# Sums of squares in a two-block model: VectorE adds the two squared tiles of a pair before TensorE multiplies with ones

### What does this kernel compute?

```python
def _rmsnorm(x, g):
    xf = x.astype(jnp.float32)
    y = xf * lax.rsqrt(jnp.mean(xf * xf, axis=-1, keepdims=True) + EPS)
    return (y * g.astype(jnp.float32)).astype(x.dtype)
...
# cross attention, per head of width 256
qn = _rmsnorm(q, gq)
kn = _rmsnorm(mk, gk)
...
# mLSTM, per head of width 256
hm = _rmsnorm(hm, ml_norm_g[l].reshape(ML_HEADS, 1, ML_HD))
y_ml = (_merge_heads(hm) * jax.nn.sigmoid(ml_o.astype(jnp.float32))).astype(dt)
...
# model norms of width 1024
u = _rmsnorm(x, g_mlp[l]) @ w_ff1[l]
...
h = h + rmsnorm(mixed, norm_mix_post_w[layer])
f = rmsnorm(h, norm_ffn_pre_w[layer])
f = jnp.square(jax.nn.relu(f @ w_up[layer])) @ w_down[layer]
h = h + rmsnorm(f, norm_ffn_post_w[layer])
```

### What was edited?

In cross attention, in the mLSTM and in five model norms, VectorE adds the second squared tile of each pair onto the first, in place, and TensorE multiplies only the sum with ones. The sums of squares of the Mamba mixer and of the two input norms are as before. In the mLSTM loop the sums move from between the two halves of unit `o` to behind the whole unit; VectorE's new addition stands between the division and the convolution.

```diff
             def cross(i, j):
+                if j is not None:
+                    dve.wait_ge(S("c_sq"), j + 1)
+                    tt(c_sq[:, 0:4:2], c_sq[:, 0:4:2], c_sq[:, 1:4:2], ALU.add).then_inc(S("c_pair"), 1)
                 split()
...
+            def mlstm_pair(j):
+
+                dve.wait_ge(S("m_sq"), j + 1)
+                tt(m_sq[:, 0], m_sq[:, 0], m_sq[:, 1], ALU.add).then_inc(S("m_pair"), 1)
...
                 mlstm_divide(i - 1)
+                mlstm_pair(i - 1)
                 mlstm_conv(i)
                 mlstm_scale(i - 1)
...
             mlstm_divide(3)
+            mlstm_pair(3)
             gated("gx", 2, True)
...
+            def pair(n, b):
+
+                sq = cells(SQ, KT, T)
+                dve.wait_ge(S("n_sq"), 4 * n + b + 1)
+                tt(sq[:, 2 * b], sq[:, 2 * b], sq[:, 2 * b + 1], ALU.add).then_inc(S("n_pair"), 1)
...
                     if g is not None:
                         lower(dst, g, b, 0)
+                    pair(n, b)
...
                         last = tt(d, d, v, ALU.add) if add else V.tensor_copy(d, v)
                         last.then_inc(S(f"deep{c % 2}"), 1)
+                        pair(n, c)
...
                 added("norm_mix_post_w_2", b, 4).then_inc(S("r_post"), 1)
                 if b > 0:
                     lower(res, "norm_ffn_pre_w_2", b - 1, 2)
+                    pair(3, b - 1)
             lower(res, "norm_ffn_pre_w_2", 3, 2)
+            pair(3, 3)
             split()
...
             def cross_sums(j):
 
-                pe.wait_ge(S("c_sq"), j + 1)
-                for n in range(4):
-                    last = mm(bank(3, 2, T)[:, n // 2], ones, c_sq[:, n], n % 2 == 0, n % 2 == 1)
+                pe.wait_ge(S("c_pair"), j + 1)
+                for n in range(2):
+                    last = mm(bank(3, 2, T)[:, n], ones, c_sq[:, 2 * n])
                 last.then_inc(S("c_ss"), 1)
...
             def mlstm_sums(j):
 
-                pe.wait_ge(S("m_sq"), j + 1)
-                for d in range(2):
-                    last = mm(bank(6, T), ones, m_sq[:, d], d == 0, d == 1)
-                last.then_inc(S("m_ss"), 1)
+                pe.wait_ge(S("m_pair"), j + 1)
+                mm(bank(6, T), ones, m_sq[:, 0]).then_inc(S("m_ss"), 1)
...
                 half(v, 1, H0, TOK)
-                half(o, 0, H0)
+                unit(o, H0)
                 mlstm_sums(i - 1)
-                half(o, 1, H0)
...
             def norm(n, b):
 
-                pe.wait_ge(S("n_sq"), 4 * n + b + 1)
-                for k in (2 * b, 2 * b + 1):
-                    last = mm(bank(7, T), ones, cells(SQ, KT, T)[:, k], k == 0, k == KT - 1)
+                pe.wait_ge(S("n_pair"), 4 * n + b + 1)
+                last = mm(bank(7, T), ones, cells(SQ, KT, T)[:, 2 * b], b == 0, b == 3)
                 if b == 3:
                     last.then_inc(S("n_ss"), 1)
```

More of the change, by code:

```diff
@@ L1068, in lower, with four @@
                         ALU.mult, ALU.subtract).then_inc(S("n_lo"), 1)
-            def four(stage, dst, add, g=None):
+            def pair(n, b):
+                sq = cells(SQ, KT, T)
+                dve.wait_ge(S("n_sq"), 4 * n + b + 1)
+                tt(sq[:, 2 * b], sq[:, 2 * b], sq[:, 2 * b + 1], ALU.add).then_inc(S("n_pair"), 1)
+            def four(stage, dst, add, n, g=None):
                 for b in range(4):
@@ L1095, in added @@
                 return last
-            four("out", res, True, "g_mlp")
+            four("out", res, True, 0, "g_mlp")
             split()
@@ L1110, in hidden, with deep @@
                     low(2 * c + U0, q, "f_hi", c + c0 + 1, "f_lo")
-            def deep(stage, dst, add, stop):
+            def deep(stage, dst, add, n, stop):
                 for b in range(16):
@@ L1122, in deep @@
                         last.then_inc(S(f"deep{c % 2}"), 1)
+                        pair(n, c)
             dve.wait_ge(S("n_r"), 1)
             hidden("up", 0)
-            deep("down", res, True, 16)
+            deep("down", res, True, 1, 16)
             nt = cells(2048, KT, T)
@@ L1281, in _ @@
                 low(2 * i + M0, dst, "mix_hi", i + 5, "mix_lo")
-            four("out2", mix, False)
+            four("out2", mix, False, 2)
             scaled(2, mix, 0)
@@ L1293, in _ @@
             hidden("up2", 16)
-            deep("down2", mix, False, 14)
+            deep("down2", mix, False, 4, 14)
             scaled(4, mix, 0)
```

### What did one profiled run look like?

How to read it: one execution, slowest core, us unless ns; L and a number is a source line. 1 busy time by engine, 2 the same in 40 slices (tenths; PEclk the granted TensorE clock), 3 DMA queues, 4 the chain that set the end, 5 groups by cost and what they waited for, 6 DMA issues and landing times.

```text
span 1301.8 us, 22386 instructions
## 1 busy us (share of the span) xinstructions
PE 1239.6 (95%) x9906; PEld 1214.4 (93%) x9906; DVE 814.8 (63%) x916; ACT 638.5 (49%) x699; POOL 29.6 (2%) x35
## 2 busy tenths in 40 slices
PE   5999999999999999999999999998989998999996
PEld 4899999999999999999989989887889997999996
DVE  3755666777655556775346568888865554777443
ACT  4444444667644354544334457667655443554330
POOL 4100000000000000000000000000000000000000
PEclk7999999999999999999999999999989998999998
DMA  6534344554465544556554644544446552556540
GB/s 221 180 126 148 112 148 152 153 170 142 162 196 193 175 162 149 186 174 225 188 169 147 186 146 130 178 146 149 143 146 200 171 181 96 162 181 205 198 130 33
DMA packets 210240, 210.27 MB, mean 162 GB/s; under 512 B 6476, under 2 KB 207564, under 8 KB 210144
## 3 DMA queue, kind: packets, MB, share of 16 engines
q1 hardware_dynamic: 207600, 200.30, 47.8%
q0 software_dynamic: 1968, 7.64, 2.0%
q10 hardware_dynamic: 576, 0.90, 0.2%
HBM read 207.73 MB, written 1.09 MB: 160 GB/s over the span
## 4 chain that ended last, share of the span: by engine, by line
PE 75%; DVE 13%; ACT 9%; issue 2%; POOL 1%; DMA 0%; ACTq 0%; DVEq 0%
PE ps L234 67%; PE ps L1311 6%; DVE arena L959 4%; DVE w_lo L202 3%; ACT w_hi L196 3%; ACT arena L515 1%; DVE arena L1200 1%; ACT L405 1%; DVE arena L1216 1%; ACT arena L735 1%; PE ps L243 1%; DVE x_lo L842 1%; PE ps L1314 1%; POOL arena L361 1%; DVE arena L1088 0%
## 5 line engine op out<-in xcount | busy, mean ns | idle before, releaser
L234 PE MATMUL ps<-x_hi,w_hi 128*128 128x256 f32 x2768 | 797.5, 288 | 23.3 <-DVE w_lo L202 10.3
L234 PE MATMUL ps<-x_lo,w_hi 128*128 128x256 f32 x2768 | 787.3, 284 | 0.0
L234 PE MATMUL ps<-x_hi,w_lo 128*128 128x256 f32 x2768 | 787.2, 284 | 0.0
L202 DVE TENSOR_TENSOR w_lo<-raw,w_hi 128x2048 fp32r<-128x2048 f32 x189 | 433.3, 2297 | 274.5 <-ACT w_hi L196 274.4
L234 PEld LDWEIGHTS ps<-x_hi,w_hi 128*128 128x128 f32 x2768 | 535.2, 193 | 29.7 <-issue 25.3
L234 PEld LDWEIGHTS ps<-x_lo,w_hi 128*128 128x128 f32 x2768 | 535.4, 193 | 0.8
L234 PEld LDWEIGHTS ps<-x_hi,w_lo 128*128 128x128 f32 x2768 | 535.2, 193 | 0.0
L196 ACT CAST w_hi<-raw 128x2048 fp32r<-128x2048 f32 x189 | 357.1, 1898 | 120.3 <-PE ps L234 120.2
L1311 PE MATMUL ps<-arena 128*128 128x256 f32 (+3 forms) x448 | 67.8, 340 | 12.5 <-DVE arena L1216 10.2
L1311 PE MATMUL ps<-arena,cst 128*128 128x256 f32 (+1 forms) x256 | 63.2, 389 | 16.6 <-POOL arena L365 9.5
L1311 PEld LDWEIGHTS ps<-arena 128*128 128x128 f32 (+2 forms) x448 | 54.2, 169 | 20.4 <-DVE arena L1216 11.2
(11 more groups left out here) (158 smaller groups left out, 677.0 us busy)
## 6 DMA issues: line engine op xcount, KB each, us to landing
raw<-in_w_in SPq DMA_DIRECT2D x170, 512.0 KB, 4.5
raw<-in_w_ff SPq DMA_DIRECT2D x64, 512.0 KB, 4.5
raw<-in_w_up SPq DMA_DIRECT2D x32, 512.0 KB, 4.6
raw<-in_w_down SPq DMA_DIRECT2D x32, 512.0 KB, 4.4
raw<-in_w_mem_kv SPq DMA_DIRECT2D x16, 512.0 KB, 4.6
raw<-in_w_out SPq DMA_DIRECT2D x16, 512.0 KB, 5.2
raw<-in_w_ssm_proj SPq DMA_DIRECT2D x16, 512.0 KB, 4.5
raw<-in_w_x_proj SPq DMA_DIRECT2D x8, 512.0 KB, 4.4
```

The source lines that it names most:

```text
L202: nc.vector.tensor_tensor(w_lo[:, s], raw[:, s], w_hi[:, s].bitcast(FP32), ALU.subtract)\
L234: last = nc.tensor.matmul(dst, l, r, start=start and k == 0 and m == 0, stop=stop and k == nk - 1 and m == 2)
```

### What were the times without the change?

| | |
|---|---|
| time, median of 3 runs | 1303.78 us (1301.88 to 1304.02) |
| time of the profiled execution | 1303.67 us |
| its span | 1301.8 us |
| mean granted TensorE clock | 0.979 |
| PE busy | 1239.6 us (95%), 9906 matmul records |
| DVE (VectorE) busy | 814.8 us (63%), 916 instructions |
| ACT (ScalarE) busy | 638.5 us (49%), 699 instructions |
| chain that ended last | PE 75%, DVE 13%, ACT 9% |

### What was expected?

TensorE was taken as the limit nearly everywhere, except the mLSTM loop, where the chain runs through ScalarE and VectorE for 70 us. 8.9 us gained against about 4.7 lost made it 4 us faster: 1299.6 us, range 1294.5 to 1304.5.

### What happened to the run time?

New time over old: 0.9979, so close to no change.

The changed kernel takes 1300.29 us (median of 10 runs, 1299.44 to 1302.04) against 1303.78 us: ratio 0.9979, 95% interval 0.9971 to 0.9987. By the medians it is 3.5 us faster. By the means of the ten runs of each kernel (1303.24 and 1300.50 us) it is 2.7 us, which is also what the ratio says, with an interval of 1.7 to 3.8 us. Runs of one and the same kernel differ by up to 2.6 us, so a median of few runs can be off by about a microsecond. Part of the spread can be seen in the profiles: a stretch of 84 weight products behind the Mamba mixer, which the change doesn't touch, takes 11.6 to 12.9 us in the six profiles of this study, as the granted clock stays low there for a longer or shorter time.

A forecast was written before the change was run, and what follows sets the result against it.

The forecast's parts named there:

- a gain of 8.9 us outside the chain of the mLSTM loop: Cross attention and model norms: about 8.5 us together, and 0.4 from the last mLSTM sum.
- a loss of 4.7 in it: mLSTM loop: 2.5 us later in the first iteration, 1.1 in each of the next two.
- The price of a product: Products with ones: 0.43 us of TensorE each; 32 removed, 13.9 us of TensorE.
- The model norms: Five norms: MLP norm of block one 1.7 us, two behind down projections 0.75 each, two around block-two output 0.9 each.
- the step that was too large: Cross attention: returns all of its 3.5 us, since its additions fall into VectorE's idle time.
- The mLSTM: mLSTM loop: later sums cost 2.5 us first; convolution behind square and addition costs 1.1 us in each of the next two.
- the last sum: Last mLSTM sum, which stands among gate units: gives 0.4 us.
- its bad case: mLSTM splits 2.5 us or more late every iteration, TensorE's clock drops, serial norms give nothing: 1307 us; slower chance 0.13.

### Why was the prediction right, and where two of its terms were off?

**The cause.** The kernel became 3.5 us faster by the medians (1303.78 to 1300.29 us; 2.7 us by the means) because TensorE, the limiting engine, makes 32 fp32 products with ones fewer, and only that little because the mLSTM loop gives back more than half of the gain. With the mLSTM alone put back as it was, the kernel took 1294.49 us, 9.0 us under the kernel before (7.9 by the means); with the mLSTM part alone it took 1307.38 us, 3.9 us above it (4.2 by the means). No run takes cross attention or a norm by itself: the shares of these stages below are read from the chains of the two kernels. Forecast were 1299.6 us, as a gain of 8.9 us outside the chain of the mLSTM loop and a loss of 4.7 in it.

**The price of a product.** It was said that a product with ones takes 0.43 us of TensorE. It held: where no other engine's work was in the way, four products fewer shortened the chain by 1.73 us, ahead of the first MLP. The weight products next to them, of the same 256 columns, follow each other in 0.12 us. The Trainium skill, "FP8 and Floating Point Precision", section "TensorE Precision Notes", says that a true fp32 product makes four passes through the array; the trace agrees roughly, with 0.43 us against four times 0.12, which is 0.48.

**The model norms.** It was said that the norm ahead of the first MLP gives 1.7 us, the two behind a down projection 0.75 each and the two around the second block's residual 0.9 each, since part of the removed products ran in the shadow of the last squares or is replaced by a serial addition. The traces have 1.7, 0.9 and 0.9, and 0.9 and 1.0. Twenty removed products (8.7 us) so gave 5.3. Behind a down projection the chain had been one row of eight products, 3.47 us; it became copy, square, addition, product, 2.6 us, and the first three products run beside it.

**Cross attention: the step that was too large.** It was said to return all of its 3.5 us because the additions fall into VectorE's idle time. It returned 2.7. VectorE was idle, but TensorE came for the sum just as the addition ended: in the second iteration the addition ends at 73.96 us, and TensorE, whose weight products follow at 0.12 us, would have gone on at 73.88. Its first product with ones starts at 74.02. The group with the two products then takes 1.11 us on the chain instead of 0.87, three times out of four: 0.24 us each, 0.7 us in all. Of the 0.24 us, 0.14 are the later start; the traces don't show what the rest is. The step that failed is the inference from an idle engine to a free result; what had to be read was the time between the square's end and TensorE's next look.

**The mLSTM: right in mechanism, a term short.** It was said that the later place makes the first iteration 2.5 us longer, and the convolution behind square and addition makes the second and third 1.1 us longer each. Measured from the time of the first split behind SiLU, it is 2.45, 1.10 and 1.12 us: 4.67 us against 4.7. Without a low clock behind its longest wait, in the kernel with the mLSTM part alone, the net loss on the chain was 4.2 us, where the forecast had 4.7 less 0.4 for the last sum. Two single changes bear out both halves: with the sum put back between the halves of the unit but the addition kept, the kernel took 1298.25 us and ScalarE waited 1.53 us for the convolution; with the addition taken out but the sum left behind the unit, it took 1301.03 us and ScalarE waited 2.65 us for TensorE and none for the convolution.

**The clock.** The sum had no term for it and kept it for its bad case. In the changed kernel TensorE waits 2.96 us for the low part of a weight at the end of the loop; behind the wait the granted clock averages 0.57 over 4 us. Most products there are 0.21 us apart instead of 0.12, which is the 1.2 GHz level, and the unit takes 7.47 us instead of 5.75. Of these 1.7 us, 0.9 take the place of waiting: at full speed TensorE waits 0.45 us at the unit behind and is held up a little there, as the kernel with the mLSTM part alone shows. From the end of the long wait to the gate stage's mLSTM products that kernel takes 19.5 us and the changed one 20.3. The 0.8 us between them make TensorE's net loss in the mLSTM 5.0 us instead of the 4.3 that followed from the forecast. The Trainium skill, "TensorE: Matmul & The Clock Gate", section "What's actually happening", says that the array has two clock states, 1.2 and 2.4 GHz, set by how busy it has been of late; the trace agrees in both levels. The mLSTM part on the kernel before had a wait of 2.95 us and a granted clock of 1.00 behind it, so the length of the wait alone didn't decide; what did, no run here shows.

**The balance.** Cross attention was put 0.7 us too high and the mLSTM's loss 0.7 too low, for want of a term for the clock, against 0.3 us more from the norms than forecast: the traces have 8.1 - 5.0 = 3.1 us, the medians 3.5, the means 2.7, the forecast 4.2. The two misses point the same way, so the forecast of the gain was a third too high by the traces, with the time still within the range. The profile's own difference of 4.1 us looks like a hit but holds 1.1 us from an opening that the change doesn't touch. By the medians the part outside the mLSTM is worth 9.0 us, by the means 7.9, where the traces add up to 8.1; the interval of that run (6.5 to 9.6 us) holds all three.

### What carries over to other kernels?

Work moved off the limiting engine is worth its whole price only where no result is waited for; the new step's latency is set against the time between the producer's end and the consumer's next look, and idle time on the new engine says nothing about that. Before a product is moved later, follow what its reader does afterwards in its fixed list: here the inverse root stood ahead of SiLU and the weight splits, so a sum worth 0.43 us delayed the weights of the next units by 2.5 us in the first iteration. When two such delays meet at one wait, test them apart: their costs overlap (2.8 and 5.8 us alone, 5.3 together, by the means of the runs), and taking out the larger alone still leaves 2.8 us lost. And where runs of one kernel differ by 2 us, a difference of 1 us between two medians of five runs says little: compare means and chains too.

### What was not expected of the hardware?

The length of a wait didn't say whether TensorE's clock fell behind it. The wait of 2.96 us was followed by the low clock in the changed kernel, and so was a longest wait of 2.40 us in the kernel with the late sum and no addition (its unit took 7.46 us), while the 2.95 us of the mLSTM part alone were not. Where the clock fell, the unit took 1.7 us more; in the changed kernel 0.8 us of it were left at the end of the loop, as the next weight was late in any case. From these profiles it can't be said beforehand which wait will do it. In the changed kernel the lower level set in 1.1 us after TensorE had started again, at 329.94 us, and ended near 333.4 us, while TensorE was busy throughout.
